# Softmax state in one-column instructions, inverse norm steps on GpSimd, gate prefix sums on TensorE

**Profiler page.** The page is one execution under the profiler, slowest core; times in us unless marked ns, Lnnn a source line. Parts: engine busy times, 40 slices in busy tenths (PEclk is TensorE's granted clock), DMA queues, the critical chain, the costliest instruction groups (busy, mean ns, idle before and its releaser), DMA issues. The chain is left out here.

```text
span 751.7 us, 10572 instructions; the slowest of 8 cores (736.0 to 751.7 us)
## 1 busy us (share of the span) xinstructions
PE 609.7 (81%) x3938; PEld 560.2 (75%) x3938; DVE 458.9 (61%) x867; ACT 319.5 (43%) x586; POOL 321.0 (43%) x112
## 2 busy tenths in 40 slices
PE   0235897694988968998998997947889999998995
PEld 0135897694887857887888795836689999997884
DVE  3475288866796569678998586666644445434314
ACT  2117454672644254455624431347344433245221
POOL 0041424244556292456446453307524555337740
PEclk9998859696998988999999899986999999999999
DMA  8978967412792648422545247009805554465501
GB/s 241 324 218 259 313 205 197 127 52 101 273 286 77 172 144 276 161 98 94 169 158 196 67 158 241 1 7 319 288 30 168 168 167 147 162 231 190 196 1 56
DMA packets 47522, 126.61 MB, mean 168 GB/s; under 512 B 3761, under 2 KB 23788, under 8 KB 46320
## 3 DMA queue, kind: packets, MB, share of 16 engines
q1 hardware_dynamic: 47472, 125.93, 51.8%
HBM read 124.80 MB, written 1.12 MB: 168 GB/s over the span
## 5 line engine op out<-in xcount | busy, mean ns | idle before, releaser
L604 POOL TENSOR_TENSOR w_lo<-w_raw,w_hi 128x1024 fp32r<-128x1024 f32 (+1 forms) x42 | 104.0, 2485 | 221.2 <-ACT w_hi L854 221.2
L1469 POOL TENSOR_TENSOR o_lo<-o_raw,o_hi 128x1536 fp32r<-128x1536 f32 (+2 forms) x24 | 101.5, 4242 | 102.2 <-ACT o_hi L1479 102.2
L85 PE MATMUL p_acc<-h_hi,w_hi 128*128 128x256 f32 x328 | 100.0, 305 | 3.6 <-DVE h_lo L981 3.6
L86 PE MATMUL p_acc<-h_lo,w_hi 128*128 128x256 f32 x328 | 96.2, 293 | 0.0
L87 PE MATMUL p_acc<-h_hi,w_lo 128*128 128x256 f32 x328 | 96.0, 293 | 0.0
L85 PE MATMUL p_acc<-w_hi,h_hi 128*128 128x264 f32 (+2 forms) x272 | 86.6, 318 | 2.6 <-DVE q_b L1185 2.2
L85 PE MATMUL o_bank<-o_hi,in_t_hi 128*128 128x384 f32 (+1 forms) x256 | 85.1, 333 | 3.0 <-DVE in_t_lo L1618 3.0
L1569 DVE TENSOR_TENSOR o_lo<-o_raw,o_hi 128x1536 fp32r<-128x1536 f32 (+2 forms) x24 | 56.0, 2334 | 51.2 <-ACT o_hi L1479 51.2
L87 PE MATMUL o_bank<-o_hi,in_t_lo 128*128 128x384 f32 (+1 forms) x256 | 83.0, 324 | 0.0
L86 PE MATMUL o_bank<-o_lo,in_t_hi 128*128 128x384 f32 (+1 forms) x256 | 82.9, 324 | 0.0
L86 PE MATMUL p_acc<-w_lo,h_hi 128*128 128x264 f32 (+2 forms) x272 | 82.0, 301 | 0.0
(11 more groups left out here) (187 smaller groups left out, 1402.9 us busy)
## 6 DMA issues: line engine op xcount, KB each, us to landing
o_raw<-in_w_gate_up SPq DMA_DIRECT2D x12, 1536.0 KB, 8.0
w_raw<-in_w_pan SPq DMA_DIRECT2D x34, 512.0 KB, 5.4
tokens<-in_w_ada SPq DMA_DIRECT2D x32, 512.0 KB, 6.6
bias<-nf_rows SPq DMA_DIRECT2D x24, 512.0 KB, 6.7
o_raw<-in_w_down SPq DMA_DIRECT2D x7, 1536.0 KB, 7.7
tokens<-in_x_tok SPq DMA_DIRECT2D x19, 512.0 KB, 8.5
x_half<-in_x_half SPq DMA_DIRECT2D x9, 1024.0 KB, 7.4
ada<-in_w_ada SPq DMA_DIRECT2D x16, 512.0 KB, 15.4
```

Of the source, the lines that this page charges most:

```text
L85: nc.tensor.matmul(out, a_hi, b_hi, start=first, stop=False)
L86: nc.tensor.matmul(out, a_hi, b_lo, start=False, stop=False)
L604: nc.gpsimd.tensor_tensor(w_lo[:, slot, :, 0:w], raw_part(n), f32(w_hi[:, slot, :, 0:w]), ALU.subtract)\
L1469: nc.gpsimd.tensor_tensor(lo, whole, hi, ALU.subtract).then_inc(w_lo_pool, 1)
```

**Old kernel.**

- median of 3 runs: 756.27 us (755.51 to 764.26)
- the profiled execution: 753.45 us
- its span, slowest core (core 1): 751.7 us (all cores: 736.0 to 751.7)
- TensorE busy: 609.7 us, 81%
- VectorE busy: 458.9 us, 61%
- GpSimd busy: 321.0 us, 43%
- ScalarE busy: 319.5 us, 43%
- DMA: 126.6 MB, 168 GB/s over the span

**Reference program.**

```python
h = rms_norm(x, g_norm_mix) * (1 + scale_a) + shift_a
qa, ka, va, qb, kb, vb, f_logit = split(h @ w_in)   # 512, 128, 128, 512, 512, 512, 8 columns
log_f = log_sigmoid(f_logit + b_forget)             # (S, 8), a forget gate for each head of group b
ya = swa_sink_attention(qa, ka, va, sinks, slopes)  # 8 heads, 2 key heads: a band of two 64-token chunks
yb = forgetting_attention(qb, kb, vb, log_f)        # 8 heads, all earlier tokens
y = concat(rms_norm(ya, g_grp_a), rms_norm(yb, g_grp_b))
x = x + gate_a * (y @ w_out)
h = rms_norm(x, g_norm_ffn) * (1 + scale_f) + shift_f
x = x + gate_f * ((silu(g) * u) @ w_down)           # g, u = split(h @ w_gate_up), 2816 each
return rms_norm(x, g_final)
```

**Patch.** The scores are made negative: a query is evicted times -1/8, the masks and the band change sign, the running extreme is a minimum, and exp gets the scale -1. `m_run`, `den_run` and the temporaries go; each unit has its own columns, and finds those of the unit one key group earlier through `former`. Where an instruction worked on the two columns of a unit there are now two on one column each, with the other operands as per-partition scalars; for the first key group the minimum is written directly as the state and nothing else is computed. For group a, alpha is exp(sink + m_neg), two activations. Variance and newton step of norm groups 1 to 4 go from VectorE to GpSimd, the newton step one tick after the variance; three of the transposes are a tick later. The late totals are one or two ticks later, two of the passes of late sums start a tick later. `lg` holds three blocks of zeros and the four of the group, so that TensorE adds the blocks before by three shifted products, and the step by four; VectorE's prefix sums go, and the rows are saved by four transfers in place of one. The edits to masks and band, the counters and the memset are left out below.

```diff
+        self.former = [place.get(("b", g - 1, p, s)) if kind == "b" else None for kind, g, p, s in self.units]
...
             extra[first + 4].append(("rs", g))
-        extra[0].append(("rs", 1))
-        self.rt_at = {2: 1, 8: 2, 12: 3, base[0] + 7: 4}
+            extra[first + 5].append(("nw", g))
+        extra[0] += [("rs", 1), ("nw", 1)]
+        self.rt_at = {2: 1, 9: 2, 13: 3, base[0] + 8: 4}
...
-        for v, first in enumerate((base[0] + 9, base[1] + 3, base[2] + 8, base[3] + 2)):
...
-            self.late_sum_at[first + DT] = v
-            extra[first + DT].append(("late1", v))
+            self.late_sum_at[first + DT + 1] = v
+            extra[first + DT + 1].append(("late1", v))
...
-                    sp.wait_ge(E["nf_saved"], 16 * (g + 1))
+                    sp.wait_ge(E["nf_saved"], 64 * (g + 1))
...
-                    sp.dma_start(d["nf_rows"][g].rearrange("h (b t) -> (h b) t", t=P), nf_sb[:, :]).then_inc(E["nf_saved"], 16)
+                    for b in range(4):
+                        sp.dma_start(d["nf_rows"][g, :, b * P:(b + 1) * P], nf_sb[b * HB:(b + 1) * HB, :]).then_inc(E["nf_saved"], 16)
...
+            def variance(g):
+                c0, n = plan.stats[g]
+                pool.wait_ge(E["sq_done"], c0 + n)
+                nc.gpsimd.tensor_scalar(var[:, c0:c0 + n], ss[:, c0:c0 + n], 1.0 / D, EPS, ALU.mult, ALU.add).then_inc(E["v_set"], 1)
+
+            def newton(g):
+                c0, n = plan.stats[g]
+                c = slice(c0, c0 + n)
+                pool.wait_ge(E["v_set"], g + 1)
+                pool.wait_ge(E["r_set"], g + 1)
+                small(nc.gpsimd.tensor_tensor(rt[:, c], rstd[:, c], rstd[:, c], ALU.mult))
+                after_small()
+                small(nc.gpsimd.tensor_tensor(rt[:, c], rt[:, c], var[:, c], ALU.mult))
+                after_small()
+                small(nc.gpsimd.tensor_scalar(rt[:, c], rt[:, c], -0.5, 1.5, ALU.mult, ALU.add))
+                after_small()
+                nc.gpsimd.tensor_tensor(rstd[:, c], rstd[:, c], rt[:, c], ALU.mult).then_inc(E["rs_done"], 1)
...
-                flat = lg[:, :, :].rearrange("p h b -> p (h b)")
-                nc.tensor.matmul(bank[0:HB * 4, 0:P], flat, upto[:, :], start=True, stop=False)
-                nc.tensor.matmul(bank[0:HB * 4, 0:P], before[:, :, :].rearrange("p h b -> p (h b)"), k.ones[:, :], start=False, stop=True)
-                nc.tensor.matmul(bank[:, P:P + HB], k.ones[:, :], total[:, :], start=True, stop=True).then_inc(E["job_done"], 1)
+                nc.tensor.matmul(bank[0:HB * 4, 0:P], lg[:, 3:7, :].rearrange("p b h -> p (b h)"), upto[:, :], start=True, stop=False)
+                for back in range(1, 4):
+                    nc.tensor.matmul(bank[0:HB * 4, 0:P], lg[:, 3 - back:7 - back, :].rearrange("p b h -> p (b h)"), k.ones[:, :], start=False, stop=back == 3)
+                for b in range(4):
+                    last = nc.tensor.matmul(bank[:, P:P + HB], k.ones[:, :], lg[:, 3 + b, :], start=b == 0, stop=b == 3)
+                last.then_inc(E["job_done"], 1)
...
-                    nc.scalar.activation(hi, src, ACT.Copy).then_inc(E["job_hi"], 1)
+                    scale = -SCALE if dense[item[1]][0] == "q" else 1.0
+                    nc.scalar.activation(hi, src, ACT.Copy, scale=scale).then_inc(E["job_hi"], 1)
...
-                    act.wait_ge(E["m_ready"], u + 1)
+                    if kind == "b" and g == 0:
+                        act.wait_ge(E["l_done"], u + 1)
+                    else:
+                        act.wait_ge(E["m_ready"], M_AT[u])
                     for hd in range(2):
-                        nc.scalar.activation(prob[u % 2][:, hd, 0:w], prob[u % 2][:, hd, 0:w], ACT.Exp, bias=negm[:, u, hd:hd + 1],
-                                             scale=SCALE, accum_out=dn[:, u, hd:hd + 1]).then_inc(E["e_done"], 1)
-                    if kind == "a" or g:
+                        nc.scalar.activation(prob[u % 2][:, hd, 0:w], prob[u % 2][:, hd, 0:w], ACT.Exp, bias=m_neg[:, u, hd:hd + 1],
+                                             scale=-1.0, accum_out=dn[:, u, hd:hd + 1]).then_inc(E["e_done"], 1)
+                    if kind == "a":
+                        act.wait_ge(E["consts_in"], 16 * 6)
+                        for hd in range(2):
+                            last = nc.scalar.activation(alpha[:, u, hd:hd + 1], sink[:, j, hd:hd + 1], ACT.Exp, bias=m_neg[:, u, hd:hd + 1])
+                        last.then_inc(E["alpha_ready"], 1)
+                    elif g:
                         act.wait_ge(E["d_ready"], D_AT[u])
-                        nc.scalar.activation(alpha[:, u, :], diff[:, u, :], ACT.Exp, scale=SCALE).then_inc(E["alpha_ready"], 1)
+                        nc.scalar.activation(alpha[:, u, :], diff[:, u, :], ACT.Exp).then_inc(E["alpha_ready"], 1)
...
-                old = None
-                if kind == "a":
-                    old = sink8[:, j, :]
-                elif g:
-                    after_small()
-                    dve.wait_ge(E["job_free"], A["g", g - 1] + 1)
-                    small(nc.vector.tensor_tensor(mo[:, u, :], m_run[:, s, hc], del8[:, g - 1, hc], ALU.add))
-                    old = mo[:, u, :]
...
+                lowest = m_neg if kind == "b" and g == 0 else least
                 for hd in range(2):
                     last = nc.vector.tensor_tensor_reduce(out=prob[u % 2][:, hd, 0:w], in0=sc[hd][:, 0:w], in1=bias[u % 3][:, hd, 0:w],
-                                                          scale=1.0, scalar=INV_SCALE * NEG * 4, op0=ALU.add, op1=ALU.max,
-                                                          accum_out=mx[:, u, hd:hd + 1])
+                                                          scale=1.0, scalar=-4 * NEG, op0=ALU.add, op1=ALU.min,
+                                                          accum_out=lowest[:, u, hd:hd + 1])
                 last.then_inc(E["l_done"], 1)
-                dve.wait_ge(E["l_done"], u + 1)
                 if kind == "a":
-                    small(nc.vector.tensor_tensor(mo[:, u, :], mx[:, u, :], old, ALU.max))
                     after_small()
-                    new = mo[:, u, :]
-                elif g == 0:
-                    new = mx[:, u, :]
-                    small(nc.vector.tensor_copy(m_run[:, s, hc], mx[:, u, :]))
-                else:
-                    after_small()
-                    small(nc.vector.tensor_tensor(m_run[:, s, hc], mx[:, u, :], old, ALU.max))
-                    after_small()
-                    new = m_run[:, s, hc]
-                nc.vector.tensor_scalar(negm[:, u, :], new, -SCALE, None, ALU.mult).then_inc(E["m_ready"], 1)
-                if old is not None:
-                    nc.vector.tensor_tensor(diff[:, u, :], old, new, ALU.subtract).then_inc(E["d_ready"], 1)
+                    dve.wait_ge(E["l_done"], u + 1)
+                    for hd in range(2):
+                        last = nc.vector.tensor_scalar(m_neg[:, u, hd:hd + 1], least[:, u, hd:hd + 1], nsink[:, j, hd:hd + 1], None, ALU.min)
+                    last.then_inc(E["m_ready"], 1)
+                elif g:
+                    v = plan.former[u]
+                    dve.wait_ge(E["job_free"], A["g", g - 1] + 1)
+                    dve.wait_ge(E["l_done"], u + 1)
+                    dve.wait_ge(E["m_ready"], M_AT[v])
+                    moved = lambda hd: step[:, g - 1, 2 * j + hd:2 * j + hd + 1]
+                    for hd in range(2):
+                        last = nc.vector.tensor_scalar(m_neg[:, u, hd:hd + 1], m_neg[:, v, hd:hd + 1], moved(hd), least[:, u, hd:hd + 1],
+                                                       ALU.add, ALU.min)
+                    last.then_inc(E["m_ready"], 1)
+                    dve.wait_ge(E["m_ready"], M_AT[u])
+                    for hd in range(2):
+                        last = nc.vector.tensor_scalar(diff[:, u, hd:hd + 1], m_neg[:, u, hd:hd + 1], m_neg[:, v, hd:hd + 1], moved(hd),
+                                                       ALU.subtract, ALU.subtract)
+                    last.then_inc(E["d_ready"], 1)
...
-                inv = rden[:, s, hc]
+                inv = rden[:, u, :]
                 if kind == "a":
-                    dve.wait_ge(E["alpha_ready"], D_AT[u])
-                    small(nc.vector.tensor_tensor(dtmp[:, s, hc], dn[:, u, :], alpha[:, u, :], ALU.add))
+                    dve.wait_ge(E["alpha_ready"], A_AT[u])
+                    for hd in range(2):
+                        last = nc.vector.tensor_scalar(den[:, u, hd:hd + 1], dn[:, u, hd:hd + 1], alpha[:, u, hd:hd + 1], None, ALU.add)
+                    small(last)
                     after_small()
-                    small(nc.vector.reciprocal(inv, dtmp[:, s, hc]))
+                    small(nc.vector.reciprocal(inv, den[:, u, :]))
                     after_small()
...
                 if g == 0:
-                    dve.wait_ge(E["e_done"], 2 * u + 2)
```

(50 more changed lines are left out.)

50 lines of the change are left out of this document (33 added, 17 removed).

**Estimate beforehand.** TensorE's 73 us of waits, nearly all ending on VectorE, which stands for GpSimd, bound the kernel. Waits 31.8 plus clock 12.6, less 4.8, 0.4 and 4, gave 35.2 us: from 756.3 to 721 us, range 701 to 742.

**After the run.** Run time went down by 4.7%.

720.02 us in the median of four runs (719.73 to 721.77), against 756.90 before: a ratio of 0.9525, 95% interval 0.9484 to 0.9566. Forecast were 721, in a range of 701 to 742. That the two agree so closely is luck: in the profiled execution two of the eight cores ran for 159 us at a granted clock of 0.81, and the slowest core was one of them. On two other chips the same kernel measured 0.9339 (0.9254 to 0.9424) and 0.9337 (0.9275 to 0.9400), which is 706 us where before takes 756. These two ratios compare fast executions alone, two of four and two of six; the others took 709 to 755 us, with some cores at a lower clock. So the change is worth about 50 us where no core is held back; the sum of the prediction had 35.

A forecast was written before the change was run, and what follows sets the result against it.

The forecast's parts named there:

- first rival: One column stands as two do: the new softmax-state instructions still wait for GpSimd; 735 us, chance 0.13.
- (a): Products L786, 195 to 390 us: waits for the low part of the probabilities shrink, 12.4 - 3.1 = 9.3 us gained.
- (b): The combine at 388 us: its wait of 1.6 us goes.
- (c): Combines of group a: only 1.8 of 8.4 us gained, since L975 would stand for the same GpSimd instruction.
- (d): First gate, norm steps on GpSimd: 10.6 - 3.5 = 7.1 us gained, and 0.4 us at the third gate.
- slower rival: Small GpSimd steps cost what large ones do: 19 steps at the norm groups, 2.39 us each, 766 us; chance 0.04.
- (e): Norm group 1: the chain of four GpSimd steps ahead of the transpose L659 loses 0.4 us.
- (h): Second gate: TensorE comes earlier, the transfer of x does not; 4 us given back for this and its like.
- (g): Late totals one or two ticks later: TensorE's waits for late sums, 3.1 and 8.5 us, go; 11.6 us gained.
- (f): Gates, prefix sums on TensorE: five added products cost 1.2 us per gate, times four 4.8 us.
- Clock: TensorE's half-clock stretches behind waits, 18.9 us: two thirds, 12.6 us, come back, since some stretches stay.
- second rival: The standing moves to L975, L981 and L1209, which keep two SBUF operands; 734 us, chance 0.16.

The follow-up runs named there:

- third measurement: The changed kernel unaltered, beside the runs with the state on two columns and the norm steps on VectorE on one chip: ratio 0.9337 to before.
- first group of runs: Changed kernel on one chip with state on two columns (0.949), one column with two SBUF operands (0.9599), norm steps on VectorE (0.9471), late totals as before (0.9631).

**Why the prediction came out, and where it did not.**

- **What bounds the kernel** was read rightly: TensorE's waits on a VectorE that stands for GpSimd, the late totals, and a clock that falls behind the waits. Idle time and clock make up the whole gain; of the tests named, idle time under 55 us (48 on core 1), a clock above 0.95 after 195 us (0.99) and a first gate under 4 us (1.8) came out. The wait of 6 us left at the second gate did not (2.2), and one sign of being wrong did appear: a new wait on GpSimd at a norm group, ScalarE's 6.39 us and TensorE's 8.35 behind it.
- **One-column form.** The forecast (none stands) holds and the first rival falls. The price was taken too low, 0.06 to 0.17 us against 0.21 to 0.28, without effect. The instructions of L1131 and L1136 take 0.261 to 0.277 us on all eight cores, with GpSimd at work or not. By the Trainium skill, page "VectorE: DVE Perf Modes", section "What auto-detection actually checks", read to the letter, one column into one column would be equal and could stand; it did not, and the measurement decides. The prediction's own reason, that a per-partition scalar beside one SBUF operand is not stretched, was read from L1136, which has a PSUM operand too; L1200 with 64 columns in SBUF stands up to 1.7 us, so the other half of the reason, the single column, was needed. Of the terms, (a) came to 12.4 - 7.4 = 5.0 us of the predicted 9.3; of what is left there, 5.8 us follow a late sum in VectorE's queue, and the late sums themselves waited for their rows (18.6 us of idle time before L1261). (b) did not come: 1.8 us of combines are left. The part undone measures 14 us, clock included, where (a) to (c) had 12.7 without the clock: a like size, by other shares.
- **Group a, (c), failed.** I took 1.8 us off; 2.4 were added. The step was "Groups 2 and 3 are covered by the tick that the transposes were moved": it looked at TensorE's transpose, and not at ScalarE, which waits in order for a variance that stands in GpSimd's queue.
- **First gate, (d):** 10.6 to 1.8 us, forecast 3.5. Small GpSimd steps 0.19 to 0.24 us on average, forecast 0.28; the slower rival falls with it, and (e) is 0.7 us on core 1.
- **Second gate, (h), failed.** I left its 6.8 us and gave 4 back, because a transfer was late. It is 2.2 us on core 1; in the mean of the cores 6.1 before and 1.1 now. Two parts that I gave nothing for at this gate are at work: with the late totals as before it is 4.2 us in the mean, and with the prefix sums on VectorE 7.9 on the two cores read. GpSimd still awaits the transfer of x there, 7.4 us in place of 14.4. It comes earlier because the clearing of the late row moved with the totals: SyncE issues the transfer of x within 2 us behind the load that waits for this clearing. The prediction noted the move under (g), and gave it nothing here. With the late totals as before both waits are long again: over the eight cores SyncE's longest wait for the clearing is 20.9 to 22.6 us before, 9.4 to 10.6 in the changed kernel (third measurement) and 17.7 to 19.3 with the totals as before; GpSimd's wait for x is 10.6 to 15.0, 5.1 to 6.5 and 9.9 to 13.1. That run's slowest core, 195 to 290 us:

```profile
SPq L596 <- POOL late_sum L680: 27.2, 2, 19.3
...
POOL x_half L657 <- DMA x_half<-in_x_half: 10.3, 1, 10.3
```

- **Prefix sums, (f):** forecast 4.8 us of work; 3.6 went when they were undone, of the 4.3 in the table. That they buy back their price at the second gate was not foreseen.
- **Late totals, (g):** 11.6 to 0.8 us, forecast 0. That the clock's cost rises most when they are undone was not foreseen.
- **Clock:** 12.6 forecast, 18.0 measured in the mean, and 24.6 on core 1 (41.4 to 16.8), whose rows the sum used: the term that was mis-sized most. Two thirds of eight stretches was too careful, and the stretches ahead of 171 us and at the second gate, which also shrank, were not in the sum.

The second rival (standing moves to L975, L981, L1209) is right in part: L1026 and L1032, the former first two, still stand up to 2.6 and 4.6 us, but the late sums do not stand more. The sum was 11 to 15 us too small, and not by one error: (a) to (c) gave some 10 us less than it had, the second gate and (h) 9 more, so that idle time on core 1 fell by 25 us where the sum had 27; what it lacked is mainly the clock. The measurement on record was 12 to 14 us too long (718.1 - 706.5 by the two cores' spans, 720 - 706 by the ratios). That the two errors cancel is luck. Had all cores kept their clock, 706 would have lain near the low end of the range. Two of the rivals' sums are off by 1 to 3 us in their own terms (the first's "less 8" is 4.8 + 0.4 + 4 = 9.2; half of (a) to (c) and 4 us of clock are 10.4, not 12); no verdict hangs on it.

**What to carry to other kernels.**

When VectorE shares its time with large GpSimd instructions, write small state updates on one column, with one SBUF tensor operand and the rest as per-partition scalars: twice 0.27 us each time is better than 0.16 us that becomes 2.3. Both halves are needed, as the one-column form with two SBUF tensors and L1200 with 64 columns show. Before a small step is moved to a busy queue, look at who waits in order for its result, not only at the last reader. Price every wait on TensorE with the stretch at half clock behind it; here that added 18 us to 31.

**What was not expected of the hardware.**

A pair of cores at a granted clock of 0.81, neither of the two levels of the trace before. The same window of the changed kernel's profile on core 5 and on core 6, of the same die:

```profile
core 5: us, PE busy (x) PEld busy (x) DVE busy (x) ACT busy (x) POOL busy (x), PEclk, DMA share, GB/s
286.00:445.00 159.00, 159.00 (x1129) 148.65 (x1129) 101.41 (x250) 69.91 (x151) 82.26 (x34) 0.81 0.44 147
...
core 6: us, PE busy (x) PEld busy (x) DVE busy (x) ACT busy (x) POOL busy (x), PEclk, DMA share, GB/s
286.00:445.00 159.00, 151.43 (x1201) 139.44 (x1199) 113.84 (x283) 73.09 (x162) 82.18 (x33) 1.00 0.45 147
```

Core 5 has no idle time there, and 1129 products are recorded on it, 1237 on core 1 (above). On the chip of the first group of runs the traces show such stretches of up to 15 us on nearly every pair; on that of the second, 134 to 141 us in all on six cores with the prefix sums on VectorE, and on the four cores of one die with the variance ahead in its tick. The Trainium skill, page "TensorE: Matmul & The Clock Gate", section "Seeing it yourself", describes a current limiter that takes a whole die to 13/16. The value agrees; a whole die was held in the last of these runs, and one pair of a die in the changed kernel.

A reciprocal of two columns from SBUF to SBUF (L1161 and L1188, 0.166 us) was never held: 0.165 to 0.167 us in all 128 on the eight cores of the changed kernel, 32 of which began beside a GpSimd instruction.
